# Second experts: rows prepared two pairs ahead of the gate product instead of one

### Which function is being tuned?

```python
def hier_moe_2(h, w_group, b_group, w_router, b_router, w_gate, w_up, w_down):
    ...
    top_v, top_i = lax.top_k(e_logits, TOP_K)
    top_w = jax.nn.softmax(top_v, axis=-1) * g_w
    expert_id = g_idx[:, None] * EXPERTS_PER_GROUP_2 + top_i
    combine = jnp.sum(jax.nn.one_hot(expert_id, N_EXPERTS_2, dtype=jnp.float32) * top_w[..., None],
                      axis=1).astype(h.dtype)
    out = jnp.zeros_like(tok)
    for e in range(N_EXPERTS_2):
        a = jax.nn.silu(tok @ w_gate[e]) * (tok @ w_up[e])
        out = out + combine[:, e:e + 1] * (a @ w_down[e])
    return out.reshape(bsz, t, d)
```

### Which lines change?

On all three engines the preparation of a pair (selection, gather, scaling, turned gates) is put two pairs ahead of its gate product. The preparations of pairs 0 and 1 stand before the loop, and pass q prepares pair q+2. The buffers `hgp`, `sel` and `wsel` stay at two each, `back` at four.

```diff
@@ TensorE
-            gather(0, 0), gather(0, 1), turn_back(0)
+            for q in range(2):
+                gather(q, 0), gather(q, 1), turn_back(q)
             for q in range(N_PAIRS2):
-                more = q + 1 < N_PAIRS2
+                more = q + 2 < N_PAIRS2
                 gate_up(q)
                 if q > 0:
                     turn_act(q - 1)
                 if more:
-                    gather(q + 1, 0)
+                    gather(q + 2, 0)
                 if q > 1:
                     scatter(q - 2)
                 if more:
-                    gather(q + 1, 1)
+                    gather(q + 2, 1)
                 if q > 0:
                     down(q - 1)
                 if more:
-                    turn_back(q + 1)
+                    turn_back(q + 2)
@@ VectorE
-            select(0)
-            gather(0)
+            for q in range(2):
+                select(q)
+                gather(q)
             for q in range(N_PAIRS2):
-                more = q + 1 < N_PAIRS2
+                more = q + 2 < N_PAIRS2
                 if more:
-                    select(q + 1)
+                    select(q + 2)
                 activate(q)
                 if more:
-                    gather(q + 1)
+                    gather(q + 2)
@@ ScalarE
-            gather(0), turn_back(0)
+            for q in range(2):
+                gather(q), turn_back(q)
             for q in range(N_PAIRS2):
-                more = q + 1 < N_PAIRS2
+                more = q + 2 < N_PAIRS2
                 silu(q)
                 if q > 0:
                     leave_act(q - 1)
                 if more:
-                    gather(q + 1)
+                    gather(q + 2)
                 if q > 0:
                     leave(q - 1)
                 if more:
-                    turn_back(q + 1)
+                    turn_back(q + 2)
```

### Where does the old version spend its time?

The page is one execution under the profiler, slowest core; times in us unless marked ns, Lnnn a source line. Parts: engine busy times, 40 slices in busy tenths (PEclk is TensorE's granted clock), DMA queues, the critical chain, the costliest instruction groups (busy, mean ns, idle before and its releaser), DMA issues.

```text
span 1648.9 us, 16545 instructions
## 1 busy us (share of the span) xinstructions
PE 1478.8 (90%) x6910; PEld 899.5 (55%) x6910; DVE 486.1 (29%) x1027; ACT 281.7 (17%) x569; POOL 104.6 (6%) x95
## 2 busy tenths in 40 slices
PE   6946668999959999999999898995899999999995
PEld 4714337778734666477645777864434434344331
DVE  1653323101131372263560111314121222212223
ACT  2023112000031213211221232001111111111111
POOL 0000000000002341242100000000000000000000
PEclk9979678999979999999999999996999999999998
DMA  8449220877751202222112223346799999999970
GB/s 307 181 153 402 108 102 1 301 260 258 266 192 51 103 0 102 66 88 103 51 51 102 103 92 113 106 150 254 316 419 428 425 426 427 426 428 427 426 337 27
DMA packets 31357, 353.63 MB, mean 214 GB/s; under 512 B 7308, under 2 KB 7692, under 8 KB 9008
## 3 DMA queue, kind: packets, MB, share of 16 engines
q1 hardware_dynamic: 31280, 352.53, 54.0%
HBM read 351.47 MB, written 1.05 MB: 214 GB/s over the span
## 4 chain that ended last, share of the span: by engine, by line
PE 86%; DVE 8%; ACT 2%; DMA 2%; issue 1%; SPq 0%; DVEq 0%; ACTq 0%
PE bank L715 17%; PE bank L1293 13%; PE bank L721 8%; PE bank L954 7%; PE bank L1315 7%; PE bank L1197 5%; PE bank L1269 4%; PE bank L968 3%; PE bank L1036 3%; PE bank L1327 2%; PE bank L1043 2%; PE bank L1071 2%; PE bank L1185 2%; DVE zone L1574 1%; PE bank L783 1%
## 5 line engine op out<-in xcount | busy, mean ns | idle before, releaser
L715 PE MATMUL bank<-zone,ring 128*128 128x256 f32 (+1 forms) x992 | 289.5, 454 | 1.6 <-ACT zone L1952 1.0
L715 PEld LDWEIGHTS bank<-zone,ring 128*128 128x128 f32 x992 | 190.9, 193 | 98.3 <-issue 78.3
L721 PE MATMUL bank<-ring,zone 128*128 128x512 f32 x288 | 125.9, 598 | 5.1 <-DVE small L1494 5.1
L1293 PE MATMUL bank<-ring,zone 128*64 128x512 f32 x544 | 119.2, 594 | 0.0
L954 PEld LDWEIGHTS bank<-zone,ring 128*128 128x128 f32 x1024 | 115.5, 192 | 3.4 <-issue 3.4
L954 PE MATMUL bank<-zone,ring 128*128 128x128 f32 x1024 | 115.6, 275 | 0.0
L1293 PE MATMUL bank<-zone 128*64 128x512 f32 x480 | 105.2, 593 | 0.0
L721 PEld LDWEIGHTS bank<-ring,zone 128*128 128x128 f32 x288 | 55.1, 192 | 73.6 <-issue 68.1
L1197 PE MATMUL bank<-zone,ring 128*128 128x256 f32 x384 | 84.2, 379 | 0.0
L1293 PEld LDWEIGHTS bank<-ring,zone 128*64 128x64 f32 x544 | 38.3, 137 | 74.0 <-issue 74.0
L1197 PEld LDWEIGHTS bank<-zone,ring 128*128 128x128 f32 x384 | 72.4, 190 | 9.6
(11 more groups left out here) (321 smaller groups left out, 1506.4 us busy)
## 6 DMA issues: line engine op xcount, KB each, us to landing
ring<-w_up_dram SPq DMA_DIRECT2D x32, 2048.0 KB, 10.0
ring<-w_in_dram SPq DMA_DIRECT2D x24, 2048.0 KB, 8.4
ring<-w_down_dram SPq DMA_DIRECT2D x22, 2048.0 KB, 15.1
ring<-w_gate_dram SPq DMA_DIRECT2D x18, 2048.0 KB, 11.4
zone<-w_down_dram SPq DMA_DIRECT2D x18, 2048.0 KB, 16.3
zone<-w_up_dram SPq DMA_DIRECT2D x16, 2048.0 KB, 15.5
zone<-w_gate_dram SPq DMA_DIRECT2D x14, 2048.0 KB, 12.1
ring<-w_ada_dram SPq DMA_DIRECT2D x12, 2048.0 KB, 8.8
```

The lines of the kernel that those rows point to most:

```text
L715: m = e.matmul(banks[b][:, 0:n], w[:, k, j * P:(j + 1) * P], rhs(k), start=(k == 0), stop=(k == KD - 1))
L721: m = e.matmul(banks[b][:, 0:n], lhsT(k), w[:, k, 0:n], start=(k == 0), stop=(k == KD - 1))
L1293: m = e.matmul(banks[n][cs, :], moe.hgp[q % 2][:, k, cs], w[c][:, k, :], start=(k == 0), stop=(k == KD - 1), tile_position=(0, c * SLOTS))
```

### What were the times without the change?

| | |
|---|---|
| time, median of 3 | 1652.6 us (1651.35 to 1654.97) |
| profiled execution | 1650.72 us, span 1648.9 us |
| mean granted TensorE clock | 0.951 |
| TensorE busy | 1478.8 us (90%) |
| VectorE busy | 486.1 us (29%) |
| ScalarE busy | 281.7 us (17%) |
| gathers (L1269), TensorE busy | 64.5 us, 512 matmuls |
| gate and up products (L1293), TensorE busy | 119.2 + 105.2 us |

### What happened to the run time?

New time over old: 1.0044, so close to no change.

| | time, us | |
|---|---|---|
| before | 1652.96 | median of 6 (1650.81 to 1655.23) |
| changed | 1660.73 | median of 6 (1658.62 to 1662.04) |
| ratio | 1.0044 | 95% interval 1.0031 to 1.0057 |

The change made the kernel slower: 7.8 us between the medians, 0.44% by the ratio on record, which is not the quotient of the two medians (that would be 1.0047). Both intervals lie above 1. The forecast was 1656.5 us.

What follows compares the result with a forecast made beforehand. The prediction took TensorE to set the pace in the second experts: 8.2 us for the exposed preparation less 4.3 us back from pass 14, net +3.9 us, giving 1656.5 us, range 1653.8 to 1659.5.

Steps and rivals of the forecast that it cites:

- TensorE sets the pace, so a longer lead removes no wait: Second experts' steady loop: a pair takes 29.47 us, TensorE busy 29.14, no expert rows waited for; almost no wait to remove.
- The strongest case to the contrary: Passes 0 to 13: the longer lead removes 0.33 us of hand-over per pass, 4.3 us in all, ending at 1652.2 us.
- The pass that loses its gathers shortens by 4.3 us: Pass 14, near the loop's end: without gathers it takes 25.14 us against 29.47, giving 4.3 us back.
- The exposed preparation costs 7.7 us of steps and 0.5 us of hand-over, 8.2 us: Ahead of gate product 0: pair 1's preparation overlaps with nothing and costs 8.2 us, by the durations of pair 0's preparation.
- The weight stream begins that much later too: Start of the second experts: slots are full by then, so the weight transfers also begin about 8.2 us later.

### Why was the prediction right in direction and too low in size: the exposed start, mis-sized by the clock?

**Main cause of the outcome.** Forecast were 1656.5 us, in a range of 1653.8 to 1659.5, and 1660.73 us were measured. The kernel got 0.44% slower (1.0044, interval 1.0031 to 1.0057; 1.0030 on a second chip) because the preparation of the second pair's rows now stands at the start, with no other TensorE work beside it. In two profiles of the changed kernel, the start of the second experts (from their first gather to the first gate product) took 9.5 and 10.7 us longer, while the pass near the end that lost its gathers gave back 4.36 us. The whole stage, to the end of its last down product, grew by 5.0 and 6.2 us. With the same lead of two reached by laying that one preparation between other products, the stage took 478.5 us, against 478.1 before and 483.1 and 484.3 with the change.

**"TensorE sets the pace, so a longer lead removes no wait": right.** Passes with gathers stayed at 29.47 us, with TensorE busy in all but 0.33 us. The strongest case to the contrary, that the longer lead removes those 0.33 us from every pass, did not happen in any kernel with a lead of two.

**"The pass that loses its gathers shortens by 4.3 us": right.** It took 25.11 us instead of 29.47, 4.36 us less.

**"The exposed preparation costs 7.7 us of steps and 0.5 us of hand-over, 8.2 us": this step failed, in its size.** The forecast took pair 1's preparation ahead of the first gate product as a list of steps in a row, less the 4.3 us above: +3.9 us. The list was complete; the two gathers were each put at 2.02 us, from a row at full clock, and so the term came to 8.2 us where 9.5 and 10.7 were measured. In the changed kernel they took 2.85 and 3.65 us, in its repeat 3.28 and 2.02. The granted clock fell from about 1.0 to between 0.5 and 0.7 in just these stretches, in the first case after TensorE had been busy 2.44 of 6.20 us. When matmuls of no use filled the waits, both gathers took 2.02 us, and the start was 8.5 us longer than before the change, close to the 8.2 forecast, and the stage 4.0 us longer against a forecast of 3.9. So the clock is worth 1.3 to 2.5 us of the loss by the gathers' durations (1.0 to 2.2 by the shorter start with the waits filled), varying from one execution to the next. The price stood in the profile before: the stage's first gather took 3.78 us there, at a granted clock of 0.52. An estimate from that row, with both exposed gathers at 3.78 us, would have added 3.5 us to the forecast and put 1660.0 us at its upper end. The kernel before had only one such preparation ahead of each dense product, and there the grant stayed at 1.00 from the second gather on. The Trainium skill, TensorE: Matmul & The Clock Gate, section Part 1: The HAM clock gate, says that the throttled clock is the default, that activity releases it, and that the moment of the release varies from run to run. These traces agree as far as they bear on it: the stage's first gather ran at 0.50 to 0.52 and the next one at about 1.0, and the low stretch took in most of both gathers in one execution of the changed kernel and most of the first alone in its repeat.

**"The weight stream begins that much later too": true, but no price of it shows.** With the second pair prepared behind the first gate product, which then started 9.38 us after the first gather as before the change, the stage still took 483.3 us, against 483.1 with it held up. Dense work right ahead did not protect the clock there either: the second of two exposed preparations had a gather of 3.47 us, so the clock's cost was in that 483.3 as well.

**What lies outside the stage.** The medians of the first comparison moved by 7.8 us and the stage by 6.2, against 3.9 forecast; on the second chip it was 5.1 and 5.0. The mis-sized term alone, 10.7 us in place of 8.2, would have left the time inside the range, at 1659.0 us. The rest of what was missed is 1.6 us outside the stage and 0.36 us by which the kernel before was slower in this comparison (1652.96) than in the three runs that the forecast started from (1652.6). The 1.6 us lie within the interval of the first comparison (5.1 to 9.4 us), and no run shows their cause. That the second chip's median of 1656.47 us is almost the forecast 1656.5 is luck: the kernel before ran 1.2 us faster there than the forecast's starting point.

The traces do show where executions differ ahead of the stage. In the two first profiles the stage began 3.9 us later with the change, and 3.2 of these stood already at one routing product (L899 of the kernel) at 233.06 and 236.24 us, in code that the change did not touch. From 115 to 175 us, where TensorE waits in between for weight transfers, the granted clock was 0.83 before and 0.77 after. Over all seven profiles the stage began at 1146.5 to 1148.8 us in the three with 0.76 to 0.80 there, and at 1143.7 to 1145.3 us in the four with 0.83 or 0.84; the repeated changed kernel is one of the four. That this stretch also makes up the missing 1.6 us is likely but not shown, as only the profiled executions have a trace. The kernel before alone ranged from 1648.9 to 1658.1 us in 35 runs on one chip, its slower runs with a lower mean granted clock (means of 1656.8 us in three runs at 0.946, 1650.3 us in ten at 0.951). A range that ended at 3 us above the forecast was too narrow for a kernel with this spread, and for two gathers priced only at the full clock.

### What carries over to other kernels?

A longer lead is worth only the waits it removes: look first whether any product waits for what is prepared. The prologue grows with the lead (here from one preparation to two), and what it adds is priced at its exposed latency, not at its busy time, while what it saves at the end is close to busy time; let the lead grow inside a pass, where the extra preparation has work beside it. Price short TensorE bursts with waits between them at the lower clock as well, since a row measured at full clock elsewhere is only the lower bound; look in the trace for the same step at a low granted clock.

### What did the runs show of the hardware?

In all four profiles with two exposed preparations in a row and nothing in their waits of 0.6 to 1.7 us, the granted clock fell in the second one: to 0.68 and 0.53 in its two gathers in one profile, to 0.58 in its first gather in two others, and to 0.56 in the one that followed 13.9 us of dense matmuls and a first preparation at 1.00. TensorE had been busy 2.44 of 6.20 us before the first of these falls, and 4.51 of 7.80 us before the last. A single preparation did not lower it: in the kernel before it was 1.00 over pair 1's whole preparation, and over pair 0's from the second gather on. The clock came back within about 8 us each time, ahead of the next dense product. Filling the waits kept it up (1.00 over the second preparation), without a whole-kernel gain that could be measured (1.0029 against 1.0030).

The same gather took 2.02 us at a granted clock of 1.00 and 3.78 us at 0.52 or less. A one-core kernel with waits for weights early on varied by 0.56% between executions on one chip (1648.9 to 1658.1 us), with a mean granted clock of 0.952 at the fast end and 0.946 at the slow one.
